# The 16x16 diagonal blocks of a triangular inverse solved on VectorE, and decay exponents formed from broadcast rows

**Profiler page.** How to read it: one execution, slowest core, us unless ns; L and a number is a source line. 1 busy time by engine, 2 the same in 40 slices (tenths; PEclk the granted TensorE clock), 3 DMA queues, 4 the chain that set the end, 5 groups by cost and what they waited for, 6 DMA issues and landing times. The chain is left out here.

```text
span 3362.7 us, 57300 instructions
## 1 busy us (share of the span) xinstructions
PE 3184.5 (95%) x22569; PEld 2066.8 (61%) x22569; DVE 1745.8 (52%) x3567; ACT 1475.9 (44%) x3027; POOL 637.6 (19%) x524
## 2 busy tenths in 40 slices
PE   5779999999999999999999999897999999999998
PEld 2347777777777764455445555444676767767663
DVE  1146666666666652244433334244666766666642
ACT  3135545545545531156423445234455555555521
POOL 0013322322232220011001010002323232232300
PEclk9789999999999999999999999897999999999999
DMA  9811111111111127022311012001112111111135
GB/s 376 305 40 39 41 45 34 50 41 45 50 41 45 31 65 261 0 61 67 123 32 38 25 39 88 32 16 50 36 43 55 42 54 38 54 40 42 42 109 193
DMA packets 216679, 238.16 MB, mean 71 GB/s; under 512 B 19290, under 2 KB 159780, under 8 KB 216292
## 3 DMA queue, kind: packets, MB, share of 16 engines
q1 hardware_dynamic: 216420, 234.57, 21.7%
HBM read 214.87 MB, written 19.66 MB: 70 GB/s over the span
## 5 line engine op out<-in xcount | busy, mean ns | idle before, releaser
L917 PE MATMUL ps<-hT,W 128*128 128x512 f32 (+1 forms) x2656 | 1007.9, 507 | 2.9 <-DVEq L192 2.0
L917 PEld LDWEIGHTS ps<-hT,W 128*128 128x128 f32 x2656 | 467.6, 192 | 206.0 <-issue 164.9
L1349 DVE CAST_PREDICATED arena<-mask,ps 128x384 bf16<-128x384 uint32 x448 | 252.5, 564 | 242.1 <-PE ps L986 180.0
L1168 ACT CAST arena<-ps 128x384 bf16<-128x384 f32 x384 | 166.5, 479 | 339.4 <-PE ps L973 339.0
L2352 PE MATMUL ps<-arena 128*128 128x512 f32 x712 | 311.1, 595 | 2.7 <-SPq L192 2.5
L1351 DVE CAST_PREDICATED arena<-mask,ps 128x384 bf16<-128x384 uint32 x448 | 249.9, 558 | 0.0
L2352 PEld LDWEIGHTS ps<-arena 128*128 128x128 f32 x712 | 134.6, 191 | 167.4 <-issue 162.6
L1987 PE MATMUL ps<-hT,W 128*128 128x512 f32 (+1 forms) x608 | 218.2, 493 | 0.9 <-DMA W<-in_att_w_in 0.7
L1461 POOL TENSOR_TENSOR arena<-arena 128x768 f32<-128x768 f32 (+1 forms) x32 | 43.5, 1360 | 921.2 <-ACT arena L1204 921.2
L1324 DVE SCALAR_TENSOR_TENSOR arena<-arena,vec 128x770 f32<-128x770 f32 (+1 forms) x192 | 189.6, 988 | 6.8
L986 PEld LDWEIGHTS ps<-arena 128*128 128x128 bf16 x2304 | 147.1, 99 | 50.8 <-issue 45.7
(11 more groups left out here) (290 smaller groups left out, 6105.9 us busy)
## 6 DMA issues: line engine op xcount, KB each, us to landing
arena<-in_ada_w SPq DMA_DIRECT2D x24, 2048.0 KB, 19.7
W<-in_gdn_w_in SPq DMA_DIRECT2D x95, 512.0 KB, 4.0
W<-decay_rows SPq DMA_DIRECT2D x64, 384.0 KB, 4.9
arena<-in_gdn_w_out SPq DMA_DIRECT2D x32, 512.0 KB, 10.3
W<-in_gdn_w_out SPq DMA_DIRECT2D x30, 512.0 KB, 3.4
arena<-gated SPq DMA_DIRECT2D x32, 384.0 KB, 8.2
gated<-arena SPq DMA_DIRECT2D x24, 384.0 KB, 2.4
W<-in_att_w_in SPq DMA_DIRECT2D x16, 512.0 KB, 4.0
```

Source lines behind the costliest of these rows:

```text
L917: mm = pe.matmul(ps[:, b, 0:t1 - t0], w[:, i, :], env.hT[:, i, t0:t1], start=(i == 0), stop=(i == KD - 1))
L1168: act.copy(half_cols(Xb[d], s, d), ps[:, 2 * d, 0:384].rearrange("p (c b s) -> p c b s", c=NT, s=s)).then_inc(*inxe.up(m, lv, d))
L1349: dve.copy_predicated(half_cols(Mb[d], s, d), wide(env.m4[:, d, lv]), src_m).then_inc(*inm.up(m, lv, d, "m"))
```

**Timings so far.**

| what | value |
|---|---|
| time, median of 3 | 3360.06 us (3359.83 to 3364.39) |
| span of the profiled execution | 3362.7 us |
| TensorE matmul busy | 3184.5 us, 95% |
| VectorE busy | 1745.8 us, 52% |
| ScalarE busy | 1475.9 us, 44% |
| GpSimd busy | 637.6 us, 19% |
| DMA queue q1 | 216420 packets, 234.57 MB, 21.7% of 16 engines |
| L986, level matmuls, x2304 | 166.2 us |
| L903, exponent matmuls, x128 | 42.7 us |
| L1349 and L1351, masked copies, x448 each | 252.5 and 249.9 us |
| TensorE in 300 to 1290 us (first delta-rule layer) | 985.01 of 990.00 us, granted clock 1.00 |
| TensorE in 2200 to 3230 us (second delta-rule layer) | 982.02 of 1030.00 us, granted clock 0.98 |

**Reference program.**

```python
gc = jnp.cumsum(g, axis=-1)
decay = jnp.exp(jnp.where(incl, gc[..., :, None] - gc[..., None, :], -jnp.inf))
a_mat = jnp.where(strict, jnp.einsum("bhncd,bhnmd->bhncm", kb, k) * decay, 0.0)
t_mat = a_mat + jnp.eye(cs)
sol = lax.linalg.triangular_solve(t_mat, rhs, left_side=True, lower=True, unit_diagonal=True)
qk = jnp.einsum("bhncd,bhnmd->bhncm", q, k) * decay
```

**Patch.** Levels 0 to 3 are gone. VectorE transposes the backward direction's NAT in 32x32 blocks; both are written to DRAM with a row pitch of 129 so that the 96 diagonal 16x16 blocks can be read back as one partition each. VectorE inverts them by 14 steps of two small operations, makes a bf16 copy and a transposed one, and writes both to DRAM, into arrays whose off-diagonal parts are zero; from there whole rows are read back as the start of level 4. The rank-9 exponent products are gone too: a row of decay sums is broadcast to all partitions by DMA, GpSimd adds the cap, VectorE adds a column, ScalarE exponentiates from SBUF. GpSimd no longer sets up identity matrices. The filling plan has other weights at its first two positions.

```diff
+FIRST_LEVEL = 4
+BLK = 1 << FIRST_LEVEL
+NBLK = NT * (P // BLK)
+PITCH = P + 1
...
-FILL = (10, 8, 4, 5, 5, 4, 5, 5, 3, 5, 5, 4, 5, 5, 5, 4, 7, 0)
+G_AT = 8
+FILL = (6, 5, 4, 5, 5, 4, 5, 5, 3, 5, 5, 4, 5, 5, 5, 4, 7, 0)
 AFTER = {"x": 12, "G": 15, "k": 15, "t": POS - 2}
 FIRST = {"X0": 0, "X1": 1, "V0": 2, "V1": 4, "Z0": 6, "Z1": 8, "x0": 12, "x1": 12, "G0": 16, "G1": 16}
 SPLIT = {2: (8,), 4: (5, 6, 8), 6: (4, 5, 6, 7, 8)}
-FRONT_OF_E = (6, 3)
-COST = {"E": (0.5, 0.15, 0.15, 0.15), "0": (1,) * 8, "1": (2,) * 8, "G": (0.52,) * 3, "t": (0.26,) * 3, "k": (0.26,) * 3}
+SOLVE_AT = {4: (1, 6), 5: (6, 11), 6: (11, BLK - 1)}
+COST = {"0": (1,) * 8, "1": (2,) * 8, "G": (0.52,) * 3, "t": (0.26,) * 3, "k": (0.26,) * 3}
...
+        def load_g(m):
             for d in BOTH:
-                sp.dma_start(v.ELb[32 * d:32 * d + 3], a["split"][d, m, 0:3]).then_inc(*el.up(m, 3 * d))
-                sp.dma_start(v.ELb[32 * d + 6:32 * d + 9], a["split"][d, m, 3:6]).then_inc(*el.up(m, 3 * d + 1))
-                sp.dma_start(v.ERb[32 * d + 3:32 * d + 6], a["split"][d, m, 0:3]).then_inc(*el.up(m, 3 * d + 2))
+                sp.dma_start(v.gexp[:, d], a["sums"][d, m].partition_broadcast(P)).then_inc(*gl.up(m, d))
...
+        def blocks(dram):
+            return dram.rearrange("c p n -> (c p n)").rearrange("(k x) -> k x", k=NBLK)[:, 0:BLK * P].rearrange("k (r n) -> k r n", n=P)[:, :, 0:BLK]
+        def rows(dram):
+            return dram[:, 0:P, :].rearrange("c p n -> p c n")
+        def blocks_out(m):
+            sp.wait_ge(natd.sem, natd.at(m, 0))
+            sp.dma_start(rows(a["nat"][0]), NAT[0]).then_inc(*nat_out.up(m, 0))
+            sp.wait_ge(turned.sem, turned.at(m))
+            sp.dma_start(rows(a["nat"][1]), v.turned).then_inc(*nat_out.up(m, 1))
+            sp.wait_ge(nat_out.sem, nat_out.at(m, 1))
+            for d in BOTH:
+                sp.dma_start(v.blk[NBLK * d:NBLK * (d + 1)], blocks(a["nat"][d])).then_inc(*blk_in.up(m, d))
+        def blocks_in(m):
+            sp.wait_ge(diag_in.sem, diag_in.at(m - 1, 1, 1))
+            sp.wait_ge(solved.sem, solved.at(m, "cols"))
+            for k in range(2):
+                for d in BOTH:
+                    sp.dma_start(blocks(a["inv"][k, d]), v.diagb[NBLK * d:NBLK * (d + 1), k ^ 1 ^ d]).then_inc(*diag_out.up(m, k, d))
+            sp.wait_ge(diag_out.sem, diag_out.at(m, 1, 1))
+            sp.wait_ge(rf.sem, rf.at(m - 1, "t3", 1))
+            for k, t in enumerate((Mb, MTb)):
+                for d in BOTH:
+                    sp.dma_start(t[d], rows(a["inv"][k, d])).then_inc(*diag_in.up(m, k, d))
...
+            if m in U:
+                blocks_out(m)
...
-                sp.wait_ge(ad.sem, ad.at(n, "E3"))
-                load_el(m + 1)
+                sp.wait_ge(gexp.sem, gexp.at(m, 1))
+                load_g(m + 1)
...
+            if m in U:
+                blocks_in(m)
...
+            if p < 2 * FIRST_LEVEL + 1:
+                return
+            if p < 15 and p % 2:
                 lv = (p - 1) // 2
                 s = 1 << lv
                 for d in BOTH:
-                    pe.wait_ge(inm.sem, inm.at(m, lv - 1, d, "t"))
...
+        def decay(m):
+            for d in BOTH:
+                act.wait_ge(garg.sem, garg.at(m, d))
+                act.wait_ge(ro.sem, ro.at(m - 2, NT - 1, d))
+                act.activation(flat(QKD[m % 2][d]), v.gexp[:, d], ACT.Exp).then_inc(*gexp.up(m, d))
...
-                    dve.wait_ge(aev.sem, aev.at(m - 1, ("E1", "E3")[d]))
+                    dve.wait_ge(gexp.sem, gexp.at(m, d))
                     dve.wait_ge(nlo.sem, nlo.at(m - 1, d, "low"))
                     dve.tensor_tensor(NAT[d], v.KK, QKD[m % 2][d], ALU.mult).then_inc(*natd.up(m, d))
+                dve.wait_ge(natd.sem, natd.at(m, 1))
+                dve.wait_ge(nat_out.sem, nat_out.at(m - 1, 1))
+                dve.transpose(flat(v.turned), flat(NAT[1])).then_inc(*turned.up(m))
...
+        blk, prod = v.blk[0:2 * NBLK], v.prod[0:2 * NBLK]
+        def solve(m, lo, hi):
+            if lo == 1:
+                dve.wait_ge(blk_in.sem, blk_in.at(m, 1))
+                dve.memset(flat(blk)[:, ::BLK + 1], 1.0).then_inc(*solved.up(m, "one"))
+            for t in range(lo, hi):
+                left = blk[:, 0:t, t:t + 1].broadcast_to([2 * NBLK, t, BLK - 1 - t])
+                row = blk[:, t:t + 1, t + 1:BLK].broadcast_to([2 * NBLK, t, BLK - 1 - t])
+                out, part = blk[:, 0:t, t + 1:BLK], prod[:, 0:t, t + 1:BLK]
+                if t > 1:
+                    dve.wait_ge(solved.sem, solved.at(m, (t - 1, "add")))
+                dve.tensor_tensor(part, left, row, ALU.mult).then_inc(*solved.up(m, (t, "mul")))
+                dve.wait_ge(solved.sem, solved.at(m, (t, "mul")))
+                dve.tensor_tensor(out, out, part, ALU.add).then_inc(*solved.up(m, (t, "add")))
+            if hi == BLK - 1:
+                dve.wait_ge(solved.sem, solved.at(m, (BLK - 2, "add")))
+                dve.wait_ge(diag_out.sem, diag_out.at(m - 1, 1, 1))
+                dve.tensor_copy(v.diagb[0:2 * NBLK, 0], blk).then_inc(*solved.up(m, "rows"))
+                dve.tensor_copy(v.diagb[0:2 * NBLK, 1], blk.rearrange("p a b -> p b a")).then_inc(*solved.up(m, "cols"))
+        def exponents(m):
+            for d in BOTH:
+                dve.wait_ge(gcap.sem, gcap.at(m, d))
+                g = v.gexp[:, d].rearrange("p (c n) -> p c n", c=NT)
+                dve.tensor_tensor(g, g, tab[:, COL, :, d, m:m + 1].broadcast_to([P, NT, P]), ALU.add).then_inc(*garg.up(m, d))
...
+        exponents(0)
         for n in SLOTS:
             m = n + 1
             for p in range(POS):
+                if p == G_AT and m in U and m + 1 in U:
+                    exponents(m + 1)
...
+                if p in SOLVE_AT and m in U:
+                    solve(m, *SOLVE_AT[p])
...
+        def capped(m):
+            for d in BOTH:
+                pool.wait_ge(gl.sem, gl.at(m, 1))
+                g = v.gexp[:, d].rearrange("p (c n) -> p c n", c=NT)
+                cap = (env.cap_f, env.cap_b)[d].unsqueeze(1).broadcast_to([P, NT, P])
+                pool.tensor_tensor(g, g, cap, ALU.add).then_inc(*gcap.up(m, d))
...
-                    pool.wait_ge(rf.sem, rf.at(m - 1, "t3", d))
-                    pool.tensor_copy(Mb[d], idb).then_inc(*minit.up(m, d, "m"))
-                    pool.tensor_copy(MTb[d], idb).then_inc(*minit.up(m, d, "t"))
```

More of the change, by code:

```diff
@@ L74, in shape_constants @@
     cst = np.concatenate([ident, ones, upper, lower, cap_f, cap_b, perm, cos, sin, band], axis=1)
-    mask = np.zeros((P, 2, LEVELS, P // 2), np.uint32)
-    for lv in range(LEVELS):
+    mask = np.zeros((P, 2, LEVELS - FIRST_LEVEL, P // 2), np.uint32)
+    for lv in range(FIRST_LEVEL, LEVELS):
         blk = r >> lv
@@ L81, in shape_constants @@
             cols = blk[blk % 2 == par]
-            mask[:, par, lv, :] = blk[:, None] == (cols + (1 if par == 0 else -1))[None, :]
+            mask[:, par, lv - FIRST_LEVEL, :] = blk[:, None] == (cols + (1 if par == 0 else -1))[None, :]
     return cst.astype(np.float32), mask.reshape(P, -1)
 CST_W = 7 * P + 2 * SEQ + 3 * P
-MASK_W = 2 * LEVELS * P // 2
+MASK_W = 2 * (LEVELS - FIRST_LEVEL) * P // 2
 class Sig:
@@ L164, in build @@
         env.band = env.cst[:, 7 * P + 2 * SEQ:]
-        env.m4 = env.mask[:].rearrange("p (two l c) -> p two l c", two=2, l=LEVELS)
+        env.m4 = env.mask[:].rearrange("p (two l c) -> p two l c", two=2, l=LEVELS - FIRST_LEVEL)
         env.held = ctx.enter_context(nc.semaphore("held"))
@@ L572, in fill_plan @@
         order += (["o1"] if last else ["o0", "o1"]) * (0 <= n - 1 < GU)
[L573 to L580, removed]
         order += wide
@@ L661, in gdn_phase @@
     t_ld = seq("t_ld", [(k,) for k in ("dt0", "dt1", "al0", "al1")], 16)
-    t_set = seq("t_set", [(k,) for k in ("sgn", "neg", "zero", "wpad", "r1", "r0f", "r0b", "pad", "xb0", "xb1", "el", "er", "erm0", "erm1", "off", "nid",
-                                         "capf", "capb", "hot0", "hot1")])
+    t_set = seq("t_set", [(k,) for k in ("sgn", "neg", "zero", "wpad", "r1", "r0f", "r0b", "pad", "xb0", "xb1", "off", "nid", "hot0", "hot1")])
     t_pad = seq("t_pad", [("w",)])
     t_mm = seq("t_mm", [(k,) for k in ("rows", "turn", "total")])
-    t_dve = seq("t_dve", [(k,) for k in ("z0", "z1", "abs", "pos", "sp", "g", "gcf", "gcb", "lnb", "hi", "r1", "mid", "r2", "low", "tok0", "tok1",
+    t_dve = seq("t_dve", [(k,) for k in ("z0", "z1", "abs", "pos", "sp", "g", "gcf", "gcb", "lnb", "tok0", "tok1",
                                          "kd0", "kd1", "kt0", "kt1", "neg")])
     t_act = seq("t_act", [(k,) for k in ("al", "e1", "l1", "eg", "neg0", "neg1", "kdec", "dch0", "dch1")])
-    t_row = seq("t_row", [(d, k) for d in BOTH for k in range(7)], 16)
+    t_row = seq("t_row", [(d, k) for d in BOTH for k in range(2)], 16)
     wx = seq("w_x", [(n,) for n in TILES], 16)
@@ L673, in gdn_phase @@
     wz = seq("w_z", [(m,) for m in U], 16)
```

(94 more changed lines are left out.)

44 lines of the change are left out of this document (12 added, 32 removed).

**After the run.** New time over old: 1.0787, so slower.

The changed kernel takes 3627.17 us (3620.11 to 3634.66) against 3359.94 us before, a ratio of 1.0787 with a 95% interval of 1.0768 to 1.0807: slower by 267 us. Forecast were 3325 us, 3140 to 3520.

The account below looks back on a forecast made before the run. TensorE, 95% busy, was taken to bound 32 units: 10.6 us removed, less a 9.5 us wait (28.5 us chain, about 19 us covered), leaves 1.1 us a unit, 35 in all: 3325 us, range 3140 to 3520.

Parts of the forecast that it names:

- the chain: Product to level 4: product and transpose 3 us, four DRAM trips 18, solve 6.5, hand-overs 1; sum 28.5 us a unit.
- the solve: VectorE's block inversion before level 4: estimated 0.2 us an operation, 6.5 us a unit with its copies.
- the removed work: TensorE loses half the level matmuls (220 us), exponent products and level 0: about 340 us, 10.6 us a unit.
- the wait would eat the gain: TensorE before level 4: waits 9.5 us of the 10.6 us a unit removed, leaving 1.1 us, 35 us in all.
- the four trips: Serial transfers through DRAM between product and level 4: 3, 4, 6 and 5 us, 18 us together a unit.
- the hand-overs: Passing work between the chain's links before level 4: 1 us a unit.
- The work that covers the chain: TensorE work between product and level 4: 30.5 us less 10.6 removed and 1.4 moved behind, about 19 us a unit.
- the rival: DRAM trips: small pieces cost as much as 512 bytes; 32-byte write and following read 8 us each; slower, chance 0.39.
- the strongest way to a slower kernel: DRAM trips: each small piece costs a DMA engine as much as 512 bytes; chain 34 us, about 3500; slower 0.39.
- the product 2.5 sooner: VectorE's product at the chain's start: begins some 2.5 us sooner, since it waits for no exponent from PSUM.
- 1.4 of filling moved behind: TensorE's filling work: by the new weights, an estimated 1.4 us a unit moves behind level 4's start.

**Why the prediction was wrong.**

**The main cause.** The changed kernel is 267 us slower because levels 0 to 3, some 6 us of TensorE work a unit, were replaced by a serial chain of 33 us (product, two trips through DRAM, solve, two trips back). From a unit's product to its level 4 TensorE used to take 27.9 us in the first delta-rule layer and 23.6 in the second, nearly all of it work; now it takes 33.3 and 32.8, since level 4 waits for the end of the chain. The largest piece of that chain is the solve. With its 28 small operations left out and all transfers kept, the kernel took 3346.65 us instead of 3627.17; with GpSimd's work moved behind the solve, and nothing else changed but the place of two additions, it took 3447.88 us. So the solve is worth 280 us, and about 180 of the loss come from running it while GpSimd works. The transfers with transpose and copies cost another 117 us (3346.65 against 3229.46 with nothing in their place but GpSimd's identity casts), and the removed work gives 136 back (3229.46 against 3365.09).

**The mechanism was named, its size was missed.** That TensorE is full before the change, that a chain would have to be waited out before level 4, and that the wait would eat the gain was right. TensorE idles 8.9 and 12.2 us a unit, where 9.5 was forecast, but that nearness is luck: in the first layer the chain is 4.8 us longer than forecast, and the work that covers it is some 4 us longer too, 6 with the lower clock. The time came out 302 us above the forecast and 107 above the range.

**The step that failed most, the solve: 6.5 us forecast, 15.5 measured.** The chain was put at 28.5 us and is 33.2, because the solve takes 9.0 us more than forecast, the four trips 3.2 less and the hand-overs 1 less. The solve was taken at 0.2 us an operation. That is what an operation takes when GpSimd is idle (a maximum of 215 ns over 448 products in the kernel with GpSimd's work moved), but six of GpSimd's instructions, of 0.9 to 1.8 us each, ran in the first 9 us of the solve, and operations on 14 to 44 elements took up to 1.75 us each, ending within 0.06 us of GpSimd's. The forecast looked at VectorE's load (52% busy) and not at what its instructions share with another engine. The Trainium skill's page "SBUF — State Buffer" (section "SBUF: two separate sides") has the rule: one pair of SBUF ports is shared by VectorE and GpSimd as an exclusive lock, taken by a VectorE instruction with two SBUF inputs (against a GpSimd one that reads SBUF) or by a GpSimd one, and the loser waits for the whole instruction. The traces agree: the products and additions with both operands in SBUF waited, the masked copies out of PSUM did not (0.54 us beside a running GpSimd). The kernel before runs six of the same GpSimd instructions a unit; in the unit at 466 us they fall, from 469.4 to 478.2 us, mostly beside masked copies and plain copies out of PSUM, the masked ones of 0.57 to 0.59 us.

**The work that covers the chain: taken from one unit for all 32.** The forecast read 28 us from product to level 4 in a unit of the first layer. In the second layer it is 22.8 and 24.5 us by turns, so the same chain costs 4.4 us a unit more there.

**The removed work: 10.6 us a unit forecast, 6.1 and 5.4 measured, an error that cancels.** The forecast halved the busy times of the three level matmul groups and added them, 166.2 + 166.2 + 107.5. The two groups of 166.2 us alternate matmul by matmul in one burst: 24 of them, 192 ns each and started 0.03 us apart, take 0.86 us together, and each group's busy time counts those 0.86 us whole (192 bursts x 0.865 = 166). One of the two should have been left out. The two exponent groups, 43.0 and 42.7 us, overlap less (the sixteen of a unit span 2.2 us, from 464.30 to 466.51), yet taking them away lowered TensorE's busy time by 0.9 and 1.3 us a unit, not by 2.7; why is not shown. But the forecast used the 10.6 twice: as gain, and as work gone from under the chain. Its change a unit is 10.6 - (28.5 - (30.5 - 10.6 - 1.4)), where 10.6 drops out. While TensorE waits for the chain, what was removed ahead of level 4 changes how long it idles and not how long a unit takes. So this error made the gain look large and hardly moved the forecast time.

**The clock: not in the forecast.** TensorE does the same work in the changed kernel as in the one that leaves levels 0 to 3 out with nothing in their place, yet is busy 62.9 against 59.0 us a unit, and 56.1 against 52.3: 3.8 us a unit, about 120 us in all. Windows of 4 us of the changed kernel; the columns are length, then busy us of TensorE, its weight loads, VectorE, ScalarE and GpSimd, then the granted clock, DMA share and GB/s:

```profile
574.00:578.00 4.00, 2.65 (x15) 1.72 (x13) 3.86 (x5) 1.69 (x3) 3.92 (x4) 1.00 0.49 135
578.00:582.00 4.00, 1.29 (x5) 1.29 (x6) 3.81 (x11) 0.00 (x0) 1.66 (x1) 0.62 0.00 0
582.00:586.00 4.00, 4.00 (x11) 3.17 (x11) 3.54 (x18) 0.00 (x0) 0.00 (x0) 0.53 0.00 0
586.00:590.00 4.00, 4.00 (x24) 2.99 (x23) 3.89 (x6) 1.22 (x5) 0.00 (x0) 1.00 0.38 25
```

TensorE stands still from 576.65 to 580.71 us, and the granted clock falls from 1.00 to about half, 1.2 instead of 2.4 GHz, and stays there while it works again: four scan matmuls take 1.25 us that otherwise take 0.61, and ten filling matmuls 4.32 that otherwise take 2.32. That is 2.6 us behind a wait of 4.06; behind the second wait, of 3.49 us, it is 1.8 more (four filling matmuls in 3.48 us instead of 1.88, four scan matmuls in 0.81 instead of 0.61). The 2.6 us lie ahead of level 4, where TensorE would otherwise have stood waiting for the transfer, so that in this unit only the 1.8 behind level 4 lengthen it. In the kernel before, twelve units of either layer ran at 1.00.

**What was about right.** The four trips were put at 18 us and take 14.8; the 3,072 pieces of 32 bytes cost 3.7 us, not the 6 forecast, and not the 8 of the rival. What the forecast gave as the strongest way to a slower kernel, small pieces as dear as large ones, did not happen; a chain of its length (34 us) came about by another link. The work that covers the chain was put at 19 us; of the 33.2 us in the first-layer unit shown, 7.7 are waits, which leaves 25.5, 2.6 of them owed to the lower clock, so about 23.

**How the miss adds up.** In the forecast's own terms the stretch to level 4 was to go from 28 to 28.5 us and the rest of the unit to become 1.1 us shorter (the product 2.5 sooner, 1.4 of filling moved behind), 0.6 us a unit or 19 us less, rounded there to 35. Measured, the chain is 4.8 and 4.3 us longer than forecast in the two layers, 146 us; the stretch that it replaces was 4.4 us shorter than taken in the second layer, 70 us; the rest of the unit grew by 1.3 and 0.4 us instead of falling by 1.1, some 60 us, where the lower clock behind level 4's wait is; the rounding is 16. Together that is about 290 of the 302 us.

**Busy and idle time.** Against the kernel without levels 0 to 3 (3229 us), TensorE idles 5.8 and 10.0 us more a unit, 252 us, and is busy 3.9 and 3.8 us longer, 123 us: 375 of the 398 us between the two kernels. This says where the time shows up and not what either part is worth by itself, since work or waits ahead of level 4 can stand in for each other. The rest is not traced.

**What stays open.** The transfers' own part was measured only with the solve absent, and against a kernel that has GpSimd's identity casts in their place; how chain and transfers divide when the collision is gone was not separated further. With GpSimd's work moved the chain of the unit shown is 29.3 us (743.56 to 772.88), near the 28.5 forecast, and the kernel still took 3447.88 us, so a cheap solve alone would not have made the forecast true. Whether the lower clock would vanish if TensorE were given other work in the waits was not tried. The kernels without the solve and without levels 0 to 3 were each run once.

**What to carry to other kernels.**

- Work taken off a full engine is only worth what its interleaved groups cover together: measure a burst from first start to last end in the timeline rather than adding groups. Where a serial chain takes its place, compare the chain with the whole stretch that it replaces, in every layer that has the stretch: what was removed inside it gives nothing more once the chain is the longer of the two.
- Before moving small dependent operations with both operands in SBUF to VectorE, look at what GpSimd runs in that stretch. Six of the twenty-eight operations, of 0.2 us each when alone, took 8.3 us together beside it; moving GpSimd's work behind them brought 180 us back.
- A wait of several us on TensorE can cost more than itself, since the matmuls behind it run at half clock for a while: 2.6 us behind a wait of 4.06 here, 1.8 behind one of 3.49. It costs nothing where another wait would follow anyway.

**What the runs showed of the hardware that was not expected.**

- VectorE tensor_tensor with 14 to 44 elements a partition and both operands in SBUF: 0.15 to 0.2 us alone, 0.7 to 1.75 us beside a GpSimd instruction, ending with it. Masked copies of 384 elements out of PSUM: 0.54 to 0.59 us in either case. GpSimd is slowed too: its two cap additions took 3.56 us beside the solve's small operations, and 5.02 us beside VectorE's large SBUF operations.
- Small pieces were cheaper than forecast: reading 1,536 blocks of 64 bytes took 3.3 us until the solve began, writing 3,072 of 32 bytes 3.7 us, reading 3,072 of 256 bytes 5.2 us until TensorE started. The issue of four such DMAs alone takes SyncE 2.0 to 2.2 us.
- The granted clock was 1.00, 0.62, 0.53, 1.00 in four windows of 4 us around one wait of 4.06 us.
